# A hybrid decoder block on 8 cores: a new driver for the order of mixer and FFN work, and four rsqrt steps moved from VectorE to ScalarE

## The chip, the cores and the metric

The kernel runs on all 8 cores of one Trainium2 chip. Each core computes one of the 8 sequences; there is no communication between cores. The metric is the device time of the slowest core, in microseconds. PE is TensorE, DVE is VectorE, ACT is ScalarE, POOL is GpSimd, SP is SyncE, which issues most of the loads.

## The reference

One layer for x of shape (8, 8192, 1024), and a final RMS norm:

```python
h = rms_norm(x, norm1_g) * (1.0 + sc1) + sh1
proj = h @ w_in + b_in                       # 1024 -> 2304: q, k, v, gb, gc, xs
q, k = rope(q), rope(k)
y_attn = sliding_window_attention(q, k, v, sinks)      # window 128, 8 q heads, 2 kv heads
y_conv = gc * causal_dwconv3(gb * xs, conv_w)
y = concat(rms_norm(y_attn, ...), rms_norm(y_conv, ...))
x = x + g1 * (y @ w_o)
h = rms_norm(x, norm2_g) * (1.0 + sc2) + sh2
u = h @ w_up                                 # 1024 -> 2 * 2816
gate, val = u[..., :2816], u[..., 2816:]
f = silu(causal_dwconv3(gate, ffn_conv_w, ffn_conv_b)) * val
x = x + g2 * (f @ w_down)
return rms_norm(x, final_norm_g)
```

Up to the first norm's modulation everything is float32; the matmuls take bfloat16 operands here and accumulate in float32.

## The kernel before, in words

A core's sequence is cut into 16 chunks of 512 tokens. Python generators write each chunk's work: `mixer(c)` (line 524) and `ffn(c)` (line 735). `Sched.op` (line 65) appends every operation to the list of its engine in the order of recording and adds the semaphore waits that its tiles ("cells") need. Each engine then works its list off strictly in that order, so an operation that waits holds up all that was recorded behind it on its engine, whichever generator it came from.

**mixer(c)**, in order: the rotary angles (six DVE steps into `sb_cosT`, `sb_sinT` by two ACT sines); a norm (`norm_to_hT`, line 492: four ACT squares, a short DVE chain, four `sb_xn` scalings, 32 PE transposes, 32 ACT evictions to `sb_hTm`); the input projection in 21 steps (`win_mm`, `win_ev`, `win_ss`: 17 tiles of 8 matmuls `sb_hTm,sb_wsi` and 4 small ones for v), with the short convolution on DVE and ACT; rotary in 5 steps (`rope_mm` is one permutation matmul from `sb_qkraw`, `rope_ev` three DVE operations, four for k, which goes to `sb_kz`); the rsqrt over the convolution group on a 128x512 tile (lines 625 to 635: `sb_rc_v`, `sb_rstd_c`, `sb_rc_t`), then four products into `sb_yT`; attention for 4 query blocks (`a_scores` with the exponential to `sb_pT` on ACT, `a_pv`, `a_norm` to `sb_yat`, `a_yn` to `sb_ynb`, `a_tr`, `a_ev`); the output projection (8 steps of 8 matmuls with `sb_Wo_sb`, added to `sb_xin`); and a second norm, whose 32 evictions fill `sb_hTf`.

**ffn(c)**, in order: 22 up steps. Step j does 16 matmuls `sb_hTf,sb_wsu` (gate and value) into banks 0 and 1 or, for odd j, 2 and 3; `up_e1` (ACT copy with scale to `sb_a1b`, two wide and two tiny DVE operations, a copy to `sb_gcar`) and `up_e2` (ACT Silu, DVE product to `sb_fT`). Step j's matmuls need the banks that `up_e2` of step j-2 frees. Then 176 down matmuls `sb_wdn,sb_fT` in two halves of 22 x 4 over banks 0 to 3, with four adds to `sb_xin` after each half; then the final norm (four ACT squares, a short DVE chain, four wide DVE products) and the output and next input DMAs on POOL. There is one `sb_hTf`, so mixer(k) may fill it only when the up matmuls of chunk k-1 are done.

**The driver** (lines 804 to 848) interleaves the recording of ffn(c) and mixer(c+1): each `yield` gives a cost, and the generator whose clock is behind is advanced. `stream_f` divides costs by TF = 160; `stream_m` starts mixer(k) at k - 1 + DELTA and spreads it over MSPAN. `mixer(0)` runs alone ahead of the loop, ffn(15) has no mixer beside it, so 15 FFN chunks have a mixer chunk in them.

## Time and profile before

| | |
|---|---|
| runs of the kernel before | 4523.02 and 4345.59 us, median 4434.3 |
| the profiled execution | 4346.84 us, span of its slowest core 4345.3 us |
| spans of the 8 cores | 4331.3 to 4345.3 us |
| mean granted TensorE clock | 0.881 to 0.884 of full speed |
| PE, DVE, ACT busy | 71%, 51%, 34% of the span |
| from the first transposes of the second norm in the second chunk to those in the fifteenth | 3150.56 us for 13 chunks, 242.35 us each |

The engines' shares are averages over stages with different limits. The whole time is about 15 chunks of 242 us, the mixer of the first chunk and the start-up ahead of them, and one FFN chunk alone at the end, so a change of one microsecond in a chunk moves the result by fifteen.

### The profile page before, as it was taken

To read this page: it belongs to the slowest core of one execution; us is meant where nothing else is said; L and a number is where in the kernel's file an instruction comes from. 1 tells how busy PE (TensorE), PEld (TensorE's weight loads), DVE (VectorE), ACT (ScalarE), POOL (GpSimd) and SP (SyncE) were. 2 spreads that over 40 slices of the span, in tenths; PEclk is the share of its full clock that TensorE was granted. 3 is DMA by queue.
4 is the path that set the end of the run, shared out by engine and by line. 5 is a ranking of instruction groups with operands and counts; after the bars stand their busy time and mean duration, and the time that the engine had idled before them with its cause. 6 is when DMAs were issued, how large, how long until landed. Compare 5 with 4: busy or idle time off the path is not lost.

```text
span 4345.3 us, 53531 instructions; the slowest of 8 cores (4331.3 to 4345.3 us)
## 1 busy us (share of the span) xinstructions
PE 3068.9 (71%) x15101; PEld 1373.2 (32%) x15396; DVE 2226.2 (51%) x5171; ACT 1490.9 (34%) x2915; POOL 65.1 (1%) x99
## 2 busy tenths in 40 slices
PE   0100677777888777777878787777778787777787
PEld 0000233333333333333333333333333333333333
DVE  0012446464645556564645455565646455564644
ACT  0001252433334342434333343424333342424331
POOL 0000000000000000000000000000000000000000
PEclk9655889998989999999999899989989898988998
DMA  8973122423333242424233242424233332424233
GB/s 120 140 162 116 54 101 79 137 91 127 113 100 133 70 148 67 148 84 132 101 125 118 77 148 68 148 76 138 92 122 113 97 133 66 150 72 132 90 114 108
DMA packets 208814, 479.73 MB, mean 110 GB/s; under 512 B 23200, under 2 KB 113824, under 8 KB 208032
## 3 DMA queue, kind: packets, MB, share of 16 engines
q1 hardware_dynamic: 182960, 376.16, 26.2%
q0 software_dynamic: 25568, 100.15, 10.0%
q8 instruction: 133, 2.18, 0.2%
q14 instruction: 153, 1.25, 0.1%
HBM read 465.73 MB, written 55.57 MB: 120 GB/s over the span
## 4 chain that ended last, share of the span: by engine, by line
PE 45%; DVE 24%; ACT 12%; issue 11%; DMA 5%; another core or an unknown queue 2%; SPq 1%; DVEq 1%; ACTq 0%; POOL 0%; POOLq 0%
PE ps L256 44%; DVE sb_a1b L281 6%; ACT sb_a1b L269 3%; DVE sb_fT L272 3%; ACT sb_hTm L269 3%; ACT sb_hTf L269 2%; ACT sb_cbuf L269 2%; DMA sb_fT<-w_down 2%; DVE sb_t L272 2%; DVE sb_xin L281 1%; PE ps L259 1%; DMA sb_xin<-ada_w 1%; SPq L290 1%; DVE sb_cbuf L281 1%
## 5 line engine op out<-in xcount | busy, mean ns | idle before, releaser
L256 PE MATMUL ps<-sb_hTf,sb_wsu 128*128 128x512 bf16 x5505 | 1365.2, 398 | 452.0 <-DVE sb_fT L272 281.1
L256 PEld LDWEIGHTS ps<-sb_hTf,sb_wsu 128*128 128x128 bf16 x5632 | 553.1, 101 | 1210.8 <-issue 670.1
L256 PE MATMUL ps<-sb_wdn,sb_fT 128*128 128x512 bf16 x2751 | 698.1, 398 | 66.2 <-DVE sb_fT L272 49.5
L281 DVE SCALAR_TENSOR_TENSOR sb_a1b<-ps,sb_fcw,sb_a1b 128x511 f32<-128x511 f32 x704 | 525.7, 747 | 49.6 <-ACT sb_a1b L269 11.9
L256 PE MATMUL ps<-sb_hTm,sb_wsi 128*128 128x512 bf16 x2130 | 493.5, 380 | 12.8 <-ACT sb_hTm L269 6.5
L272 DVE TENSOR_TENSOR sb_fT<-sb_a1b,ps 128x512 bf16<-128x512 f32 x352 | 241.0, 685 | 468.8 <-ACT sb_a1b L269 429.9
L269 ACT ACTIVATE sb_a1b<-sb_a1b 128x512 f32<-128x512 f32 x352 | 221.8, 630 | 562.5 <-DVE sb_a1b L281 556.2
L256 PEld LDWEIGHTS ps<-sb_wdn,sb_fT 128*128 128x128 bf16 x2816 | 280.9, 102 | 410.0 <-issue 135.2
L272 DVE TENSOR_TENSOR sb_xin<-sb_xin,ps 128x512 f32<-128x512 f32 x256 | 165.2, 683 | 468.3 <-PE ps L256 468.3
L256 PEld LDWEIGHTS ps<-sb_hTm,sb_wsi 128*128 128x128 bf16 x2176 | 212.7, 98 | 262.9 <-issue 11.8
L259 PE MATMUL ps<-sb_ident_b,sb_xn 128*128 128x128 bf16 x1024 | 83.5, 231 | 277.7 <-DVE sb_xn L276 277.7
L269 ACT ACTIVATE sb_a1b<-ps,sb_fcb,sb_fcw 128x512 f32<-128x512 f32 x352 | 271.2, 770 | 1.4 <-PE ps L256 1.4
L269 ACT ACTIVATE sb_cbuf<-sb_xin 128x1024 bf16<-128x1024 f32 x128 | 135.2, 1056 | 391.3 <-DVE sb_xin L272 385.7
L269 ACT ACT_TABLE_LOAD x35 | 44.9, 1283 | 596.3 <-DVE sb_cbuf L278 313.9
L256 PE MATMUL ps<-sb_Wo_sb,sb_yT 128*128 128x512 bf16 x994 | 239.2, 381 | 1.6
L256 PE MATMUL ps<-sb_qr,sb_kz 128*128 128x512 bf16 x254 | 116.2, 457 | 139.0 <-ACT sb_pT L269 102.3
L269 ACT ACTIVATE sb_hTf<-ps,sb_modc,sb_a2c 128x128 bf16<-128x128 bf16 x512 | 180.6, 545 | 95.7 <-PE ps L259 95.7
L269 ACT ACTIVATE sb_hTm<-ps,sb_modc,sb_a1c 128x128 bf16<-128x128 bf16 x512 | 185.6, 500 | 76.1 <-PE ps L259 76.0
L281 DVE SCALAR_TENSOR_TENSOR sb_a1b<-sb_gcar,sb_fcw,sb_a1b 128x2 f32<-128x2 f32 x704 | 154.7, 220 | 73.8 <-DVE sb_a1b L281 0.9
L269 ACT ACTIVATE sb_pT<-ps 128x512 bf16<-128x512 f32 x254 | 141.6, 595 | 100.2 <-PE ps L256 99.6
L259 PEld LDWEIGHTS ps<-sb_ident_b,sb_xn 128*128 128x128 bf16 x1024 | 72.0, 104 | 307.1 <-issue 286.1
L256 PEld LDWEIGHTS ps<-sb_Wo_sb,sb_yT 128*128 128x128 bf16 x1024 | 100.7, 98 | 121.8 <-issue 3.6
(98 smaller groups left out, 2158.0 us busy)
## 6 DMA issues: line engine op xcount, KB each, us to landing
sb_wsu<-ws_bf SPq DMA_DIRECT2D x352, 512.0 KB, 3.6
sb_wdn<-wdn_bf SPq DMA_DIRECT2D x704, 128.0 KB, 2.1
sb_wsi<-ws_bf SPq DMA_DIRECT2D x144, 512.0 KB, 3.4
sb_xin<-x POOLq DMA_DIRECT2D x32, 1024.0 KB, 7.5
out<-sb_xin POOLq DMA_DIRECT2D x32, 1024.0 KB, 5.1
sb_xin<-ada_w POOLq DMA_DIRECT2D x6, 2048.0 KB, 25.8
sb_fT<-w_down SPq DMA_DIRECT2D x22, 512.0 KB, 3.7
ws_bf<-w_up_l POOLq DMA_DIRECT2D x5, 2048.0 KB, 80.9
```

What stands on the lines that cost most here:

```text
L256: Sx.op(PE, lambda e: e.matmul(out, lhsT=lhsT, rhs=rhs, start=start, stop=stop), r, w)
L259: Sx.op(PE, lambda e: e.transpose(out, in_, ident_b[:]), list(r) + [("ident_b",)], w)
L269: Sx.op(ACT, lambda e: e.activation(out=out, in_=in_, func=func, **kw), r, w)
L272: Sx.op(eng or DVE, lambda e: e.tensor_tensor(out=out, in0=in0, in1=in1, op=op), r, w)
L281: Sx.op(DVE, lambda e: e.scalar_tensor_tensor(out=out, in0=in0, scalar=scalar, in1=in1, op0=op0, op1=op1), r, w)
L290: return Sx.op(q, lambda e: e.dma_start(out=out, in_=in_), r, w, dsem=sem, group=group)
```

## The change

Five edits. (1) The driver keeps explicit states for the two generators: an FFN chunk may start when its mixer chunk has been recorded, a mixer chunk when the FFN chunk two before it has been, and the mixer's second norm waits, in the order of recording, for `up_done` of the chunk before. DELTA goes from 0.10 to 0.20 and MSPAN from 0.84 to 0.78, and the clocks restart at every chunk instead of running on. (2) In the wide rsqrt, the two squarings and the two steps 1.5 - 0.5x go from DVE to ACT, with the constant 1.5 in a new tile `sb_c15` (shown as `sb_c`). (3) In rotary, the product with the cosine is recorded one step earlier, beside the permutation matmul, and alternates between the tiles `t1` and `ang` (`sb_rc_v`). (4) POOL gets the flag by which an engine waits for its own earlier results. (5) Three POOL helpers are defined that nothing calls.

```diff
@@ -167,7 +167,7 @@
         PE = Sx.neweng("pe", False)
         ACT = Sx.neweng("act", True)
         DVE = Sx.neweng("dve", True)
-        POOL = Sx.neweng("pool", False)
+        POOL = Sx.neweng("pool", True)
         SP = Sx.neweng("sp", False)
 
         ps = [stack.enter_context(nc.psum_tensor(f"ps{i}", [128, 512], F32)) for i in range(8)]
@@ -251,6 +251,7 @@
         halfpi = sb("halfpi", [128, 1])
+        c15 = sb("c15", [128, 1])
...
@@ -279,6 +280,18 @@
+        def ptt(out, in0, in1, op, r, w):
+            Sx.op(POOL, lambda e: e.tensor_tensor(out=out, in0=in0, in1=in1, op=op), r, w)
...
@@ -352,6 +365,7 @@
         vmemset(halfpi[:], math.pi / 2, [("halfpi",)])
+        vmemset(c15[:], 1.5, [("c15",)])
...
@@ -609,16 +623,20 @@
                 bank = rp_next()
                 info[("r", a)] = bank
                 mm(ps[bank][:, :], rperm_b[:], qkraw[:, a, :], True, True, [("rperm_b",), ("qkraw", a)], [("ps", bank)])
+                tq = t1 if a % 2 == 0 else ang
+                tq_cell = ("t1",) if a % 2 == 0 else ("rc",)
+                vtt(tq[:], qkraw[:, a, :], cosT[:], ALU.mult, [("qkraw", a), ("cosT",)], [tq_cell])
 
             def rope_ev(a):
                 bank = info[("r", a)]
-                vtt(t1[:], qkraw[:, a, :], cosT[:], ALU.mult, [("qkraw", a), ("cosT",)], [("t1",)])
+                tq = t1 if a % 2 == 0 else ang
+                tq_cell = ("t1",) if a % 2 == 0 else ("rc",)
                 vtt(t2[:], ps[bank][:, :], sinT[:], ALU.mult, [("ps", bank), ("sinT",)], [("t2",)])
                 if a < 4:
-                    vtt(qr[:, a, :], t1[:], t2[:], ALU.add, [("t1",), ("t2",)], [("qr", a, qb) for qb in range(4)])
+                    vtt(qr[:, a, :], tq[:], t2[:], ALU.add, [tq_cell, ("t2",)], [("qr", a, qb) for qb in range(4)])
                 else:
-                    vtt(kz[sK][0][0:64, :], t1[0:64, :], t2[0:64, :], ALU.add, [("t1",), ("t2",)], [("kz", sK, 0)])
-                    vtt(kz[sK][1][64:128, :], t1[64:128, :], t2[64:128, :], ALU.add, [("t1",), ("t2",)], [("kz", sK, 1)])
+                    vtt(kz[sK][0][0:64, :], tq[0:64, :], t2[0:64, :], ALU.add, [tq_cell, ("t2",)], [("kz", sK, 0)])
+                    vtt(kz[sK][1][64:128, :], tq[64:128, :], t2[64:128, :], ALU.add, [tq_cell, ("t2",)], [("kz", sK, 1)])
 
             yield from staged(5, [rope_mm, rope_ev], 1.8)
 
@@ -627,10 +645,10 @@
             vts(rstd_c[:].bitcast(I32), rc_v[:].bitcast(I32), -0.5, 1597463007.0, ALU.mult, ALU.add, rw, rw)
             yield 1.2
             for _ in range(2):
-                vtt(rc_t[:], rstd_c[:], rstd_c[:], ALU.mult, rw, rw)
+                act(rc_t[:], rstd_c[:], AF.Square, rw, rw)
                 vtt(rc_t[:], rc_t[:], rc_v[:], ALU.mult, rw, rw)
                 yield 1.2
-                vts(rc_t[:], rc_t[:], -0.5, 1.5, ALU.mult, ALU.add, rw, rw)
+                act(rc_t[:], rc_t[:], AF.Identity, rw + [("c15",)], rw, bias=c15[:, 0:1], scale=-0.5)
                 vtt(rstd_c[:], rstd_c[:], rc_t[:], ALU.mult, rw, rw)
                 yield 1.2
             for cc in range(4):
@@ -730,6 +748,7 @@
 
             yield from staged(8, [wo_mm, wo_ev], 2.2)
 
+            yield ("need_up_done", c - 1)
             yield from norm_to_hT(slot, hTf, "hTf", a2c, sh2, ("a2c",), ("modc",), [4, 7, 5, 6], junk_m, ("cbuf", 1))
 
         def ffn(c):
@@ -769,6 +788,7 @@
                 vtt(fT[:, j, :], a1b[s2][:], ps[bvv][:, :], ALU.mult, [("a1b", s2), ("ps", bvv)], [("fT", j)])
 
             yield from staged(NJ, [up_mm, up_e1, up_e2], 4.3)
+            yield ("up_done", c)
             for ph in range(2):
                 for j in range(NJ):
                     wd_ = wd_next()
@@ -803,23 +823,12 @@
 
         TF = 160.0
         TM = 152.0
-        DELTA = 0.10
-        MSPAN = 0.84
+        DELTA = 0.20
+        MSPAN = 0.78
 
         def drain(gen):
             for _ in gen:
                 pass
-
-        def stream_f():
-            for c in range(NCH):
-                for cost in ffn(c):
-                    yield cost / TF
-
-        def stream_m():
-            for k in range(1, NCH):
-                yield ("start", k - 1 + DELTA)
-                for cost in mixer(k):
-                    yield cost / TM * MSPAN
 
         for half in range(2):
             load_x(0, half)
@@ -828,24 +837,43 @@
             for half in range(2):
                 load_x(1, half)
         drain(mixer(0))
-        gf, gm = stream_f(), stream_m()
-        tf = tm = 0.0
-        df = dm = False
-        while not (df and dm):
-            if not dm and (df or tm <= tf):
+        f_c, f_gen, f_cum, f_done = 0, None, 0.0, -1
+        m_k, m_gen, m_cum, m_done = 1, None, 0.0, 0
+        f_up_done, m_wait_up = -1, None
+        while f_c < NCH or m_k < NCH:
+            f_ok = f_c < NCH and (f_gen is not None or m_done >= f_c)
+            m_ok = m_k < NCH and (m_gen is not None or f_done >= m_k - 2)
+            if m_wait_up is not None:
+                if f_up_done >= m_wait_up:
+                    m_wait_up = None
+                else:
+                    m_ok = False
+            tf_ = f_c + min(f_cum / TF, 0.999)
+            tm_ = (m_k - 1 + DELTA) + MSPAN * min(m_cum / TM, 0.999)
+            if m_ok and (not f_ok or tm_ <= tf_):
+                if m_gen is None:
+                    m_gen, m_cum = mixer(m_k), 0.0
                 try:
-                    it = next(gm)
+                    it = next(m_gen)
                     if isinstance(it, tuple):
-                        tm = max(tm, it[1])
+                        m_wait_up = it[1]
                     else:
-                        tm += it
+                        m_cum += it
                 except StopIteration:
-                    dm = True
+                    m_done, m_k, m_gen, m_cum = m_k, m_k + 1, None, 0.0
+            elif f_ok:
+                if f_gen is None:
+                    f_gen, f_cum = ffn(f_c), 0.0
+                try:
+                    it = next(f_gen)
+                    if isinstance(it, tuple):
+                        f_up_done = it[1]
+                    else:
+                        f_cum += it
+                except StopIteration:
+                    f_done, f_c, f_gen, f_cum = f_c, f_c + 1, None, 0.0
             else:
-                try:
-                    tf += next(gf)
-                except StopIteration:
-                    df = True
+                raise RuntimeError("pipeline driver deadlock")
 
         fin = [(s, s.count) for pair in sem_out for s in pair if s.count > 0]
```

How the order moves. **PE around the boundary of FFN chunk 3 and FFN chunk 4**: down matmuls of the old chunk (`sb_wdn`), transposes of the second norm (`sb_xn`), up matmuls of the new one (`sb_hTf,sb_wsu`), transposes of the next mixer's first norm (also `sb_xn`), first input projection (`sb_hTm`). Before:

```order
L256 MATMUL ps<-sb_wdn,sb_fT 128x512 x8
L259 MATMUL ps<-sb_ident_b,sb_xn 128x128 x8
L256 MATMUL ps<-sb_wdn,sb_fT 128x512 x20
L256 MATMUL ps<-sb_hTf,sb_wsu 128x512 x112
L259 MATMUL ps<-sb_ident_b,sb_xn 128x128 x16
L256 MATMUL ps<-sb_hTf,sb_wsu 128x512 x16
L259 MATMUL ps<-sb_ident_b,sb_xn 128x128 x8
L256 MATMUL ps<-sb_hTf,sb_wsu 128x512 x16
L259 MATMUL ps<-sb_ident_b,sb_xn 128x128 x8
L256 MATMUL ps<-sb_hTf,sb_wsu 128x512 x16
L256 MATMUL ps<-sb_hTm,sb_wsi 128x512 x24
```

And after the change:

```order
L257 MATMUL ps<-sb_wdn,sb_fT 128x512 x8
L260 MATMUL ps<-sb_ident_b,sb_xn 128x128 x8
L257 MATMUL ps<-sb_hTf,sb_wsu 128x512 x160
L260 MATMUL ps<-sb_ident_b,sb_xn 128x128 x8
L257 MATMUL ps<-sb_hTf,sb_wsu 128x512 x16
L260 MATMUL ps<-sb_ident_b,sb_xn 128x128 x16
L257 MATMUL ps<-sb_hTf,sb_wsu 128x512 x16
L260 MATMUL ps<-sb_ident_b,sb_xn 128x128 x8
L257 MATMUL ps<-sb_hTf,sb_wsu 128x512 x16
L257 MATMUL ps<-sb_hTm,sb_wsi 128x512 x24
```

The 20 down matmuls between the last transposes and the first up step are gone; 13 up steps instead of 10 stand ahead of the first input projection. 9 steps instead of 10 are mixed with the projection, and the last two, which stood among the rotary steps, are no longer there: rotary follows the last up step. In both orders three groups of 8 down matmuls stand between the four groups of transposes. From the last transposes of attention (`sb_ynb`) to the first of the second norm stand 84 down matmuls, where 92 stood.

**PE at the end of the same chunk's up steps**, after the change (`sb_qkraw` is rotary, `sb_qr,sb_kz` and `sb_maskb` are scores):

```order
L257 MATMUL ps<-sb_hTf,sb_wsu 128x512 x16
L257 MATMUL ps<-sb_qkraw,sb_rperm_b 128x512 x5
L257 MATMUL ps<-sb_wdn,sb_fT 128x512 x24
L257 MATMUL ps<-sb_qr,sb_kz 128x512
L257 MATMUL ps<-sb_maskb,sb_ident_b 128x512
```

Before, an up step stood after the second and the last rotary step, and the scores followed with no down matmul ahead of them. 24 down matmuls are now recorded here.

**DVE at the same place**, after the change, from the fourth rotary head's cosine product on (the last product of the FFN's up part is the `sb_fT` row):

```order
L273 TENSOR_TENSOR sb_rc_v<-sb_qkraw,sb_cosT 128x512
L273 TENSOR_TENSOR sb_fT<-sb_a1b,ps 128x512
L273 TENSOR_TENSOR sb_t<-ps,sb_sinT 128x512
L273 TENSOR_TENSOR sb_qr<-sb_rc_v,sb_t 128x512
L273 TENSOR_TENSOR sb_t<-sb_qkraw,sb_cosT 128x512
L273 TENSOR_TENSOR sb_t<-ps,sb_sinT 128x512
L273 TENSOR_TENSOR sb_kz<-sb_t 64x512 x2
L279 TENSOR_SCALAR sb_rc_v<-ps 128x512
L279 TENSOR_SCALAR sb_rstd_c<-sb_rc_v 128x512
L273 TENSOR_TENSOR sb_rc_t<-sb_rc_t,sb_rc_v 128x512
L273 TENSOR_TENSOR sb_rstd_c<-sb_rstd_c,sb_rc_t 128x512
```

Nine rotary operations stand between the last `sb_gcar` and this `sb_fT`. Before, the last `up_e1` came in the middle of the rsqrt, with all of rotary ahead of it. **On ACT** the four moved steps now stand ahead of the first exponentials:

```order
L270 ACTIVATE sb_a1b<-sb_a1b 128x512
L270 ACTIVATE sb_rc_t<-sb_rstd_c 128x512
L270 ACTIVATE sb_rc_t<-sb_rc_t,sb_c 128x512
L270 ACTIVATE sb_rc_t<-sb_rstd_c 128x512
L270 ACTIVATE sb_rc_t<-sb_rc_t,sb_c 128x512
L270 ACTIVATE sb_pT<-ps 128x512 x8
```

Before, the last `sb_a1b` was followed directly by `sb_pT`.

## Rows read from the trace of the kernel before

**Rows 1.** The page, part 1: busy time and share of the span.

```profile
PE 3068.9 (71%) x15101; PEld 1373.2 (32%) x15396; DVE 2226.2 (51%) x5171; ACT 1490.9 (34%) x2915; POOL 65.1 (1%) x99
```

**Rows 2.** PE's waits over eight chunks (1515.9 to 3458 us): total, times, longest.

```profile
PE ps L256 <- DVE sb_fT L272: 164.8, 77, 8.4
PE ps L256 <- DVE sb_gcar L284: 77.3, 19, 9.6
PE ps L256 <- ACT sb_pT L269: 55.4, 30, 8.4
PE ps L259 <- DVE sb_ynb L281: 34.4, 8, 4.9
```

**Rows 3.** Busy time of one chunk by stage; after the span: PE, PEld, DVE, ACT.

```profile
1504.14:1582.44 78.30, 54.47 (x264) 24.98 (x269) 42.60 (x95) 45.31 (x101) 3.45 (x5) 0.89 0.46 152
1582.44:1654.74 72.30, 67.18 (x327) 30.77 (x332) 40.73 (x88) 23.28 (x38) 0.00 (x0) 1.00 0.38 132
1654.74:1679.63 24.89, 11.36 (x41) 3.95 (x40) 22.33 (x42) 5.77 (x9) 0.00 (x0) 0.83 0.14 48
1679.63:1746.88 67.25, 57.38 (x298) 25.82 (x305) 30.59 (x97) 18.44 (x36) 0.00 (x0) 0.91 0.21 60
```

**Rows 4.** Timeline of PE in that chunk: start, us, instructions, [idle before].

```profile
1667.01 3.12 PE L256 MATMUL ps<-sb_hTf,sb_wsu 128*128 128x512 bf16 x8 [3.57 <-DVE sb_fT L272]
1680.37 0.59 PE L256 MATMUL ps<-sb_qr,sb_kz 128*128 128x512 bf16 x1 [8.36 <-ACT sb_pT L269]
1721.38 1.89 PE L256 MATMUL ps<-sb_wdn,sb_fT 128*128 128x512 bf16 x8
1723.10 1.89 PE L256 MATMUL ps<-sb_Wo_sb,sb_yT 128*128 128x512 bf16 x8
```

**Rows 5.** Timeline of DVE, first up steps of the next chunk.

```profile
1776.02 0.69 DVE L272 TENSOR_TENSOR sb_fT<-sb_a1b,ps 128x512 bf16<-128x512 f32 x1 [1.91 <-ACT sb_a1b L269]
1779.76 0.69 DVE L272 TENSOR_TENSOR sb_fT<-sb_a1b,ps 128x512 bf16<-128x512 f32 x1 [0.63 <-ACT sb_a1b L269]
```

**Rows 6.** Timeline of PE, an earlier chunk with nine lone up steps.

```profile
778.73 0.61 PE L259 MATMUL ps<-sb_ident_b,sb_xn 128*128 128x128 bf16 x8
853.14 1.89 PE L256 MATMUL ps<-sb_hTm,sb_wsi 128*128 128x512 bf16 x8
```

**Rows 7.** Timeline of DVE, rotary and rsqrt in the chunk of rows 3.

```profile
1656.78 0.68 DVE L272 TENSOR_TENSOR sb_fT<-sb_a1b,ps 128x512 bf16<-128x512 f32 x1
...
1659.80 0.68 DVE L272 TENSOR_TENSOR sb_t<-sb_qkraw,sb_cosT 128x512 f32<-128x512 bf16 x1
...
1661.98 0.69 DVE L272 TENSOR_TENSOR sb_t<-sb_qkraw,sb_cosT 128x512 f32<-128x512 bf16 x1
...
1669.20 0.68 DVE L272 TENSOR_TENSOR sb_t<-sb_qkraw,sb_cosT 128x512 f32<-128x512 bf16 x1
...
1672.02 0.69 DVE L278 TENSOR_SCALAR sb_rc_v<-ps 128x512 f32<-128x512 f32 x1
...
1673.35 0.69 DVE L272 TENSOR_TENSOR sb_rc_t<-sb_rstd_c 128x512 f32<-128x512 f32 x1
```

**Rows 8.** Timeline of ACT, last Silu of the chunk to the first exponentials.

```profile
1678.33 1.28 ACT L269 ACT_TABLE_LOAD   x1
1679.63 1.08 ACT L269 ACTIVATE sb_pT<-ps 128x512 bf16<-128x512 f32 x2
```

**Rows 9.** Tiles sb_rc_t, sb_yat and sb_cosT, 1500 to 1800 us: ns min/median/max.

```profile
L272 DVE TENSOR_TENSOR sb_rc_t<-sb_rstd_c x2: 691/691/691, 1673.3 to 1679.1; 128x512 f32<-128x512 f32 x2
L278 DVE TENSOR_SCALAR sb_rc_t<-sb_rc_t x2: 418/422/426, 1677.8 to 1680.7; 128x512 f32<-128x512 f32 x2
L269 ACT ACTIVATE sb_cbuf<-sb_yat x4: 629/629/630, 1687.1 to 1705.3; 128x512 bf16<-128x512 f32 x4
L269 ACT ACTIVATE sb_cosT<-sb_cbuf,sb_halfpi x2: 721/722/722, 1549.5 to 1792.9; 128x512 f32<-128x512 f32 x2
```

**Rows 10.** Timeline of PE, a late chunk where down matmuls already stand here.

```profile
3849.52 0.58 PE L256 MATMUL ps<-sb_wdn,sb_fT 128*128 128x512 bf16 x1 [5.16 <-DVE sb_fT L272]
3859.42 0.59 PE L256 MATMUL ps<-sb_wdn,sb_fT 128*128 128x512 bf16 x1 [6.79 <-DVE sb_fT L272]
```

**Rows 11.** Timeline of ACT at the chunk boundary: the 32 evictions of the second norm.

```profile
1747.59 11.29 ACT L269 ACTIVATE sb_hTf<-ps,sb_modc,sb_a2c 128x128 bf16<-128x128 bf16 x32 [5.36 <-PE ps L259]
```

7 lines of the change are left out of this document (added).

## The prediction

> **What bounds the kernel now.** I read the shares of the engines first: PE is busy 71% of the span, DVE 51%, ACT 34% [rows 1]. No engine is full, so I took PE's waits [rows 2]. PE waits for DVE products of the FFN (`sb_fT`, 164.8 us in eight chunks), for DVE at the start of a chunk (`sb_gcar`, 77.3), for the exponentials (55.4) and for `sb_ynb` (34.4). These are 41 us a chunk, and the question is which stage they lie in. So I cut one chunk at four marks: T, the first transposes of the second norm; W, the first input projection; R, the first rotary matmul; X, the first exponential [rows 3]. It takes 78.30 + 72.30 + 24.89 + 67.25 = 242.74 us, near the mean of 242.35. What to see in the table:
>
> - T to W: PE is busy 54 of 78 us. Ten up steps run with no projection to fill PE.
> - W to R: PE 67 of 72 us. PE is the bound.
> - R to X: DVE 22.3 of 24.9 us, PE 11.4. DVE is the bound, and the two long PE waits (3.57 and 8.36 us) are here [rows 4].
> - X to T: PE 57 of 67 us; the down matmuls fill most of it.
>
> **Part 1, the driver: T to W, +11.2 us a chunk.** The order puts 13 up steps ahead of the projection instead of 10, the norm and the angles being unchanged. A lone up step takes 3.74 us, the spacing of two `sb_fT` products [rows 5]. That is a loop of ACT copy, DVE, Silu, DVE, a little longer than the 3.44 us that PE needs for 16 matmuls at full clock (1.72 us for 8, the spacing of two groups [rows 4]). So 3 x 3.74 = 11.2. From below: a chunk with nine lone steps has T to W in 853.14 - 778.73 = 74.4 us [rows 6] against 78.3 with ten, 3.9 a step; PE's own 3.44 is the floor, 10.3. From above, a step of 3.44 with one wait for `sb_fT` of the mean length, 164.8 / 77 = 2.1 us [rows 2], is 5.6, together 16.8. The loop's own spacing is the row of the same operation, so I keep 3.74.
>
> At T the 20 down matmuls behind the last transposes are gone. That cover hid ACT, which needs 11.29 us for the 32 evictions [rows 11]. PE has 4 groups of transposes of 0.61 us [rows 6] and 3 groups of down matmuls of 1.72, 7.6 us, and then waits some 3 to 4 us for `sb_hTf`. I cost this at nothing in T to W, since e1 of the first up step comes behind the final norm's ACT squares, which are queued behind the same evictions in both orders. If that cover is false, it costs up to those 4 us.
>
> **Part 2, W to R, -3.7 us.** Nine up steps instead of ten are mixed with the projection. PE is the bound there, so the step takes its 3.44 us with it, and 0.3 of the stage's 5 us of idle. Bounds: -3.1, if a new wait opens at the small v matmuls; -7.2, a tenth of the stage.
>
> **Part 3, R to X: 24.9 becomes 23.9, -1.0 us.** This is where one would look for the gain, because two up steps (6.9 us of PE) leave the stage and 24 down matmuls (5.2 us) enter it. But the stage is DVE's. Its time before [rows 7]: a rotary head 2.19 (1659.80 to 1661.98), the fifth 2.82 (1669.20 to 1672.02), `sb_fT` and an `up_e1` 3.02 (1656.78 to 1659.80), the two steps that start the rsqrt 1.33. Five heads 11.6, three FFN blocks 9.1, 1.33 and two rsqrt steps 1.40 make 23.4, and with the table load and its gap 1.3 [rows 8] 24.7: it closes.
>
> After the change: 0.4 us left of the step before, five heads 11.6, one full FFN block 3.02, the last `sb_fT` alone 0.6, the rsqrt's start 1.33. Together 16.9. Then the chain on two engines up to its second ACT step 1.5 - 0.5x. Squares on ACT are 0.63 (a square of the same shape, [rows 9]), products on DVE 0.69, 1.5 - 0.5x on ACT 0.72 by the nearest activation with a bias tile. Sum 2 x (0.63 + 0.69 + 0.72) + 0.69 = 4.8, and seven hand-overs at 0.1 to 0.2 us, 0.9: 5.7. The exponentials are queued on ACT behind it, so the table load follows: 16.9 + 5.7 + 1.3 = 23.9. Within it PE waits about 9 us for the last `sb_fT`, since nine rotary operations stand ahead of it, before bank 3 is free for the fourth down matmul, and again for the first exponentials. A late chunk that already has down matmuls here shows the pattern: waits of 5.16 and 6.79 us in front of single down matmuls [rows 10]. Bounds: 22.6, if the hand-overs hide; 26.3, if each costs 0.5 us.
>
> The rows speak for and against the offload: ACT squares in 629 ns where DVE took 691, but 1.5 - 0.5x goes from 422 to about 722 [rows 9]. All told the chain gets 0.4 us longer, 1.3 with hand-overs, while DVE loses 2.2 us of work a chunk that no other DVE work is waiting to use. The Trainium skill (ScalarE: Activation LUTs, Rules for kernel authors) says that adds and multiplies belong on VectorE rather than ScalarE. By it the stage would keep its chain on DVE and end 1.3 us earlier, so that the offload costs about 20 us over fifteen chunks; the sum here has that cost in it already, by the rows.
>
> **Part 4, X to T, -1.7 us.** Attention's four blocks move at the pace of DVE and ACT, with a PE wait of about 4.3 us for the last `sb_ynb` (34.4 / 8, [rows 2]), and the few down matmuls more or less that lie between them do not change that. Behind it PE is the bound and has 84 down matmuls instead of 92: 1.7. Bounds: 0, if the second norm's transposes then wait for `sb_xn` (32 down matmuls stand in front of them, not 36); -3.4, if the clock of this stage, 0.91 of full speed, also recovers by as much again.
>
> **Small edits.** The rotary cosine product one step earlier does not shorten a stage that DVE fills; it is at most 5 gaps of 0.2 us where DVE waits for the matmul, 0 is taken. The POOL flag changes nothing, as POOL only issues DMAs; its output and input transfers stay where they are in ffn, and mixer(k) starts later, not earlier, after them. SP's weight loads follow the same order of use; the longest run of down matmuls becomes 32, shorter than the 36 before. mixer(0) and ffn(15) are as before, but for about 1 us in the first rsqrt.
>
> **Sum.** 11.2 - 3.7 - 1.0 - 1.7 = +4.8 us a chunk. Times 15: +72 us. The profiled execution was 4346.8 us, so 4419 us, 1.7% more. The median of the two runs shown (4434.3) has a run of 4523 in it; I compare with the profiled execution. A change under 2%, 87 us, counts as none.
>
> **Rivals.**
>
> (a) *Lone up steps are dearer, slower by over 2%.* The place is T to W. The three more lone steps are recorded among the final norm's and the angles' work, where one more DVE operation ahead of `sb_fT` breaks the two-bank loop. The price is the middle of 3.74 and 5.6, 4.7 us a step: 3 x 0.96 = 2.9 more, +7.7 us a chunk, +115, 4462 us; at 5.6 it is 4503. It decides from +5.8 a chunk, that is a lone step at 4.1 us. For it: 3.9 by [rows 6], and the 77.3 us of `sb_gcar` waits, 9.7 a chunk, show how little it takes at the start of a chunk. Against it: the loop of [rows 5] repeats at 3.74.
>
> (b) *The down matmuls do hide rotary and rsqrt.* If PE did its 24 down matmuls in R to X while DVE worked, and X to T shrank by the whole 5.2 us, and the early cosine products took 4 us out of the stage, the sum would be 11.2 - 3.7 - 5.0 - 5.2 = -2.7 a chunk, 4306 us; if lone steps also cost only PE's 3.44 (-0.9) and 3.4 of the 5 us of idle in W to R went, -7 a chunk, 4242 us. For it: the longest single wait of the chunk, 8.36 us, has no down matmul ahead of it today. Against it: [rows 10].
>
> (c) *The new driver gives nearly the same interleave and the time stays*, 4347 +- 15 us: the gains and losses of the four stages cancel, as the chunks with nine and with ten lone steps now take the same time within their scatter.
>
> **Chances.** Forecast 0.45, (a) 0.30, (b) 0.15, (c) 0.10. Of (b) about 0.10 is past 2%; of the forecast's own range (4370 to 4450) about 0.04 is past 4434. Faster 0.10, same 0.56, slower 0.34. The range 4300 to 4490 takes (b)'s milder form, (c), the forecast and most of (a); it leaves out the stronger form of (b) and the far end of (a).
>
> **What would show it.** 160 up matmuls from the boundary with T to W near 89 us; W to R near 69; R to X near 24, with PE waiting about 9 us for `sb_fT` ahead of the fourth down matmul and about 5 for `sb_pT`; X to T near 65.5; a PE wait of about 3 us for ACT `sb_hTf` at each boundary, which today is absent; period 247 us. R to X at 18 us or less, or T to W under 84, would prove me wrong on the side of faster; T to W over 92 on the other.

## The result, and the profile after

The changed kernel takes 4402.8 us, the median of 12 runs (4392.3 to 4586.2). In some executions of any of these kernels the cores of one die get a lower clock and take longer; the ratios leave these out, and where a median holds them the lowest run is given. The ratio to the kernel before, both on one chip, is 1.0122 [1.0109, 1.0136]: 1.2% slower. The forecast was 4419 us and a change too small to count. The profiled execution has a span of 4400.2 us.

The page of the changed kernel, part 1, against [rows 1]: ACT is busy 48 us more, DVE 32 us less; PE's rows can't be compared to the last digit, as the trace before lacks some of its matmuls.

```profile
PE 3181.4 (72%) x15396; PEld 1400.3 (32%) x15396; DVE 2194.5 (50%) x5108; ACT 1539.0 (35%) x2979; POOL 65.1 (1%) x99
```

One chunk of the changed kernel at the marks T, W, R, X of [rows 3] (window, us, then busy time and count of PE, PEld, DVE, ACT and POOL, PE's clock, DMA share, GB/s):

```profile
1767.87:1857.20 89.33, 65.56 (x298) 28.44 (x297) 50.62 (x113) 49.72 (x107) 3.42 (x5) 0.85 0.43 144
1857.20:1927.10 69.90, 64.41 (x317) 29.31 (x316) 38.06 (x82) 22.01 (x36) 0.00 (x0) 0.99 0.38 130
1927.10:1949.70 22.60, 11.35 (x34) 3.89 (x32) 17.90 (x31) 5.84 (x8) 0.00 (x0) 0.77 0.12 36
1949.70:2014.23 64.53, 56.66 (x300) 25.48 (x301) 27.77 (x92) 18.26 (x37) 0.00 (x0) 0.92 0.20 61
```

One chunk scatters by a few us, so what follows goes by means over 13 or 14 chunks of the slowest core of each profiled execution, where nothing else is said. The forecast's row stands on the one chunk of [rows 3], whose T to W is 2 us longer than the mean; so the last two rows compare the changes:

| us | T to W | W to R | R to X | X to T | period |
|---|---|---|---|---|---|
| before | 76.3 | 73.6 | 24.5 | 68.0 | 242.4 |
| forecast | 89.5 | 68.6 | 23.9 | 65.5 | 247.5 |
| after | 89.2 | 69.2 | 22.7 | 65.2 | 246.3 |
| change, forecast | +11.2 | -3.7 | -1.0 | -1.7 | +4.8 |
| change, measured | +12.9 | -4.4 | -1.8 | -2.8 | +3.9 |

Each stage moved the way that was forecast, each by 0.7 to 1.7 us more than forecast, and the errors partly cancel; 3.9 us a chunk times 15 is 59 us, and the profiled executions differ by 55. (Over all eight cores the period goes from 242.4 to 245.9.) PE's waits over eight chunks of the changed kernel, beside [rows 2] (some left out):

```profile
PE ps L257 <- DVE sb_fT L273: 142.6, 66, 5.1
PE ps L257 <- DVE sb_gcar L297: 64.8, 8, 8.2
PE ps L257 <- ACT sb_pT L270: 47.1, 32, 5.3
PE ps L257 <- ACT sb_hTf L270: 21.6, 8, 2.7
```

The stage that the offload touches, R to X, on PE (start, us, instructions, [idle before]; some rows left out):

```profile
1931.75 0.38 PE L257 MATMUL ps<-sb_qkraw,sb_rperm_b 128*128 128x512 bf16 x1 [3.84 <-DVE sb_t L273]
...
1937.75 7.43 PE L257 MATMUL ps<-sb_wdn,sb_fT 128*128 128x512 bf16 x21 [2.13 <-DVE sb_fT L273]
...
1945.66 0.38 PE L257 MATMUL ps<-sb_maskb,sb_ident_b 128*128 128x512 bf16 x1
1950.49 0.59 PE L257 MATMUL ps<-sb_qr,sb_kz 128*128 128x512 bf16 x1 [4.45 <-ACT sb_pT L270]
...
1953.71 0.66 PE L257 MATMUL ps<-sb_Vaug,sb_pT 128*128 128x65 bf16 x16
```

and on ACT:

```profile
1930.80 0.63 ACT L270 ACTIVATE sb_a1b<-sb_a1b 128x512 f32<-128x512 f32 x1 [2.44 <-DVE sb_a1b L282]
1943.06 0.63 ACT L270 ACTIVATE sb_rc_t<-sb_rstd_c 128x512 f32<-128x512 f32 x1 [11.63 <-DVE sb_rstd_c L279]
1944.58 0.72 ACT L270 ACTIVATE sb_rc_t<-sb_rc_t,sb_c 128x512 f32<-128x512 f32 x1 [0.89 <-DVE sb_rc_t L273]
1946.19 0.63 ACT L270 ACTIVATE sb_rc_t<-sb_rstd_c 128x512 f32<-128x512 f32 x1 [0.89 <-DVE sb_rstd_c L273]
1947.71 0.72 ACT L270 ACTIVATE sb_rc_t<-sb_rc_t,sb_c 128x512 f32<-128x512 f32 x1 [0.89 <-DVE sb_rc_t L273]
1948.45 1.28 ACT L270 ACT_TABLE_LOAD   x1
1949.75 1.08 ACT L270 ACTIVATE sb_pT<-ps 128x512 bf16<-128x512 f32 x2
```

Read the two together: both score tiles were there at about 1946.0 (1945.66 + 0.38), but ACT first finishes its fourth rsqrt step (1948.43), then loads the exponentials' table, then starts `sb_pT` at 1949.75. It had been idle for 11.63 us before the chain.

### The profile page after: what moved, and what is told of

It reads as the page before. It is cut to its first block, busy times and chain, and to the rows that moved or that the text cites. A ratio compares the mean times of both kernels' runs of the same rounds, so it can differ in the third digit from the quotient of the medians.

```text
span 4400.2 us, 53988 instructions; the slowest of 8 cores (4381.1 to 4400.2 us)
## 1 busy us (share of the span) xinstructions
PE 3181.4 (72%) x15396; PEld 1400.3 (32%) x15396; DVE 2194.5 (50%) x5108; ACT 1539.0 (35%) x2979; POOL 65.1 (1%) x99
## 4 chain that ended last, share of the span: by engine, by line
PE 48%; DVE 20%; ACT 11%; issue 10%; DMA 5%; another core or an unknown queue 2%; SPq 1%; DVEq 1%; ACTq 0%; POOL 0%; POOLq 0%
PE ps L257 47%; DVE sb_a1b L282 6%; ACT sb_a1b L270 3%; DVE sb_fT L273 3%; ACT sb_hTm L270 2%; ACT sb_hTf L270 2%; DMA sb_fT<-w_down 2%; PE ps L260 1%; DVE sb_xin L282 1%; ACT sb_cbuf L270 1%; DVE sb_t L273 1%; SPq L303 1%; DMA sb_xin<-ada_w 1%; DVE sb_rs_t L273 1%
## 5 line engine op out<-in xcount | busy, mean ns | idle before, releaser
L257 PE MATMUL ps<-sb_hTf,sb_wsu 128*128 128x512 bf16 x5632 | 1432.5, 410 | 411.7 <-DVE sb_fT L273 230.7
L257 PEld LDWEIGHTS ps<-sb_hTf,sb_wsu 128*128 128x128 bf16 x5632 | 565.5, 103 | 1211.0 <-issue 695.8
L257 PE MATMUL ps<-sb_wdn,sb_fT 128*128 128x512 bf16 x2816 | 760.4, 422 | 36.8 <-DVE sb_fT L273 32.9
L257 PEld LDWEIGHTS ps<-sb_wdn,sb_fT 128*128 128x128 bf16 x2816 | 294.7, 106 | 424.0 <-issue 174.1
L260 PE MATMUL ps<-sb_ident_b,sb_xn 128*128 128x128 bf16 x1024 | 85.2, 235 | 267.9 <-DVE sb_xn L277 267.8
L257 PE MATMUL ps<-sb_qr,sb_kz 128*128 128x512 bf16 x254 | 106.5, 419 | 96.8 <-ACT sb_pT L270 90.4
L260 PEld LDWEIGHTS ps<-sb_ident_b,sb_xn 128*128 128x128 bf16 x1024 | 74.4, 106 | 303.2 <-issue 284.1
L279 DVE TENSOR_SCALAR sb_rs_v<-sb_stt_ 128x1 f32<-128x1 f32 (+1 forms) x112 | 18.0, 161 | 301.9 <-ACT sb_cbuf L270 174.5
```

The costliest lines, as they stand in the source:

```text
L257: Sx.op(PE, lambda e: e.matmul(out, lhsT=lhsT, rhs=rhs, start=start, stop=stop), r, w)
L260: Sx.op(PE, lambda e: e.transpose(out, in_, ident_b[:]), list(r) + [("ident_b",)], w)
L279: Sx.op(DVE, lambda e: e.tensor_scalar(out=out, in0=in0, scalar1=s1, scalar2=s2, op0=op0, op1=op1), r, w)
```

## Experiments

The sum had come out; whether each part had, the time can't say. I split the change first, then worked on the place that the split named. In the first runs N is the forecast's working (the driver costs time, the offload adds to it), O its rival that the offload is neutral or helps. "First exponential" is the first `sb_pT` of a chunk, "first denominator" the first `sb_den`, "last up matmul" the end of the last `sb_hTf,sb_wsu`.

**Driver only.** The changed kernel with the four steps back on DVE and rotary as before.

```diff
-                act(rc_t[:], rstd_c[:], AF.Square, rw, rw)
+                vtt(rc_t[:], rstd_c[:], rstd_c[:], ALU.mult, rw, rw)
...
-                act(rc_t[:], rc_t[:], AF.Identity, rw + [("c15",)], rw, bias=c15[:, 0:1], scale=-0.5)
+                vts(rc_t[:], rc_t[:], -0.5, 1.5, ALU.mult, ALU.add, rw, rw)
```

> The changed driver with its new numbers (0.20, 0.78), but rsqrt wholly on VectorE and rotary as before. Theory N (the driver's numbers cost the time, and the offload adds to it, because the exponentials are queued on ACT behind the second 1.5 - 0.5x): the first exponential comes about 19.9 us after the first rotary matmul instead of 22.6, DVE reaches the first attention denominator about 2.4 us earlier, 15 x 2.4 = 36 us off the changed kernel's 4403, so 4367, T to W 89 and W to R 69 as in the changed kernel. Rival O (the offload is neutral or helps, all the loss is the driver's): 4403 or more, R to X 22 or more.

Measured: 4345.6 us, ratio 1.0002 [0.9984, 1.0020]. Stages 88.7, 69.0, 19.6, 65.0; period 242.35, that of before. The driver costs nothing, so both theories had it too slow: N by 21 us, O by 57. R to X is 3.1 us shorter than in the changed kernel. This kernel differs from the changed one in rotary too; from the first rotary matmul to the start of `sb_rc_v` it takes 15.84 us, with the two rotary tiles 14.69. So the early cosine products, which the forecast took at nothing, take 1.15 us out of that stretch, and the 3.9 us between the two kernels are what the offload costs less what rotary gives; no run has the new driver with the two tiles, late rotary and rsqrt on DVE. In its ACT and DVE timelines one sees why:

```profile
1928.17 1.28 ACT L270 ACT_TABLE_LOAD   x1 [14.55 <-PE ps L257]
1929.47 1.08 ACT L270 ACTIVATE sb_pT<-ps 128x512 bf16<-128x512 f32 x2
```

```profile
1925.08 0.69 DVE L279 TENSOR_SCALAR sb_rc_v<-ps 128x512 f32<-128x512 f32 x1
...
1931.45 0.69 DVE L273 TENSOR_TENSOR sb_rstd_c<-sb_rstd_c,sb_rc_t 128x512 f32<-128x512 f32 x1
...
1934.90 0.42 DVE L273 TENSOR_TENSOR sb_den<-ps,sb_esink 128x4 f32<-128x4 f32 x2
```

The chain on DVE runs to 1932.14, and the table load does not wait for it: it goes when the scores are there. The exponentials run beside the chain. In the changed kernel they run behind it, and PE waits longer for them; here its wait and what follows are:

```profile
1930.21 0.38 PE L257 MATMUL ps<-sb_qr,sb_kz 128*128 128x512 bf16 x1 [1.69 <-ACT sb_pT L270]
...
1931.99 0.66 PE L257 MATMUL ps<-sb_Vaug,sb_pT 128*128 128x65 bf16 x16
```
PE's waits for `sb_pT` in eight chunks:

```profile
PE ps L257 <- ACT sb_pT L270: 23.7, 32, 1.7
```

That is 2.9 us a chunk less than the 47.1 above. The chain itself is hardly longer on two engines: 7.06 us from the start of `sb_rc_v` to the end of the last `sb_rstd_c` here, 7.49 there (1941.74 to 1949.23).

**Offload only, old driver.** The same two lines in the kernel before.

> The kernel before, with only the two squarings and the two steps 1.5 - 0.5x moved to ACT. Theory N: before, a whole up_e1 stands in the middle of this chain on DVE; the ACT steps wait behind it and the exponentials behind them, R to X grows by about 3.5 us, attention's denominators come 2 us later, 15 x 2 = 30 us more than 4347: 4377. Rival O (DVE bounds R to X, so 2.2 us less DVE work a chunk shows in full): 15 x 2.2 = 33 us less, 4314.

Measured: ratio 1.0095 [1.0063, 1.0127]; lowest run 4380.1, close to N's 4377, and O is out. R to X is 27.5 us against 24.5. The slowest core has a period of 245.5, but at a granted clock of 0.869; cores 0 to 3, at 0.881 to 0.884 as before, have 244.5 against 242.4. Here the offload is the only edit: 3.0 us in its stage, 2.1 us a chunk.

**Rotary only.** The early cosine product in the kernel before.

```diff
             def rope_mm(a):
+                tq = t1 if a % 2 == 0 else ang
+                tq_cell = ("t1",) if a % 2 == 0 else ("rc",)
+                vtt(tq[:], qkraw[:, a, :], cosT[:], ALU.mult, [("qkraw", a), ("cosT",)], [tq_cell])
```

> The kernel before, with only the cosine products recorded one step earlier on two tiles. Theory N: DVE is full here and does the same work, at most the PE wait of 1.30 us for the fourth permutation matmul changes: 4347 within 5 us. Rival (the product leaves the path of each head, five times 0.69 us): 52 us less, 4295.

Measured: 4344.8 us, 0.9987 [0.9977, 0.9998]. Nothing to speak of, as forecast, in the time; R to X is 0.5 us shorter (24.1).

**The new driver with the old numbers** (0.10 and 0.84; steps on DVE, rotary as before).

```diff
-        DELTA = 0.20
-        MSPAN = 0.78
+        DELTA = 0.10
+        MSPAN = 0.84
```

> The changed driver with the old numbers 0.10 and 0.84, rsqrt and rotary as before. The order of every chunk is then that of the first two chunks before (nine up steps ahead of the projection, 24 down matmuls behind the last transposes). Theory N: only the positions matter; those chunks took 243.9 and 242.4 us against a mean of 242.35, so 4347 + 15 x 0.8 = 4359. Rival (explicit dependencies and clocks that restart are what costs): as slow as the changed kernel, 4400.

Measured: 4364.4 us, 1.0040 [1.0027, 1.0053]; stages 74.4, 76.0, 26.4, 67.1. N's 4359 was 5 us short. With the old numbers the new driver costs 1.5 us a chunk, and the new numbers give that back.

**Half the offload.** The changed kernel with 1.5 - 0.5x back on DVE, the squares on ACT.

```diff
-                act(rc_t[:], rc_t[:], AF.Identity, rw + [("c15",)], rw, bias=c15[:, 0:1], scale=-0.5)
+                vts(rc_t[:], rc_t[:], -0.5, 1.5, ALU.mult, ALU.add, rw, rw)
```

> The changed kernel with only the two squarings on ACT and both steps 1.5 - 0.5x back on DVE, so that the exponentials are queued behind the second squaring, 1.9 us earlier. Theory Q: the first exponential at 20.8 us after the last up step instead of 22.6 (19.6 with all on DVE), the first denominator within 0.5 us of experiment 1, so 0.5 to 1.2 us a chunk over its 4348: 4361. Rival L (each of four ACT steps costs the same): half of the 55 us stay, 4376.

Measured: 4367.0 us, 1.0025 [1.0013, 1.0037]; R to X 20.7. The period is 243.35: of the 3.9 us by which the changed kernel is behind the driver alone, half the steps keep 1.0. Rotary is the same here as in the changed kernel, so the 2.9 us between these two are the offload's alone. In the ACT timeline of a chunk the last ACT step is now the second square:

```profile
1932.93 0.63 ACT L270 ACTIVATE sb_rc_t<-sb_rstd_c 128x512 f32<-128x512 f32 x1 [2.22 <-DVE sb_rstd_c L273]
1933.58 1.28 ACT L270 ACT_TABLE_LOAD   x1
```

It comes 2.85 us behind the first square (1930.08) and frees ACT, where the changed kernel's last step starts 4.65 us behind it (1947.71 - 1943.06). So where the last ACT step ends counts more than how many steps moved. That isn't all: see the passage on the clock below.

**The scores ahead of the chain.** The changed kernel with the first block's scores and exponentials recorded before the eight rsqrt steps; only ACT's order differs.

```diff
+            a_scores(0)
             vts(rc_v[:], ps[7][:, :], 1.0 / 512, EPS, ALU.mult, ALU.add, [("ps", 7)], [("rc",)])
...
-            yield from staged(4, [a_scores, a_pv, a_norm, a_yn, a_tr, a_ev], 2.2)
+            yield from staged(4, [a_scores_rest, a_pv, a_norm, a_yn, a_tr, a_ev], 2.2)
```

> The changed kernel (4402.8) with the first block's scores and its four exponentials recorded ahead of the eight-step rsqrt chain; PE's and DVE's order is as it was, only ACT's queue differs: table load and four exponentials stand ahead of its four rsqrt steps instead of behind them. Theory Q (ACT works strictly in order, and the loss of the changed kernel is what stands behind the moved steps in that queue): from the end of the last up matmul the first exponential comes after about 19.6 us again instead of 22.6, but now the chain stands behind four exponentials, so the first denominator comes at about 32 us behind the first rotary matmul instead of 27.1, and the period is 3 to 6 us longer than 246.3: 4450 to 4490. Rival H (the loss is the hand-over latency of eight short steps between two engines, wherever they stand in the queue): the same chain, the same period, 4395 to 4410. Rival E (the exponentials were all that mattered, and the chain has slack once they are ahead): 4345 to 4370.

Measured: 4426.3 us, 1.0139 [1.0078, 1.0200]. From the end of the last up matmul, the first exponential comes 3.2 us earlier (19.3 against 22.5), and X to T is 5.1 us longer (70.3). ACT's timeline, and the DVE steps that wait on it:

```profile
1959.06 1.28 ACT L270 ACT_TABLE_LOAD   x1 [14.02 <-PE ps L257]
1960.35 1.09 ACT L270 ACTIVATE sb_pT<-ps 128x512 bf16<-128x512 f32 x2
...
1962.76 0.62 ACT L270 ACTIVATE sb_rc_t<-sb_rstd_c 128x512 f32<-128x512 f32 x1
```

```profile
1963.49 0.69 DVE L273 TENSOR_TENSOR sb_rc_t<-sb_rc_t,sb_rc_v 128x512 f32<-128x512 f32 x1 [6.92 <-ACT sb_rc_t L270]
...
1971.68 0.42 DVE L273 TENSOR_TENSOR sb_den<-ps,sb_esink 128x4 f32<-128x4 f32 x2
```

Now the chain stands behind the exponentials: DVE waits 6.92 us, and the first denominator comes 31.0 us behind the first rotary matmul, not 27.1 (1954.25 - 1927.10; these are single chunks, the means over 14 are 30.8 and 27.4). Theory Q's two signs are right; its period (3 to 6 us more) is too high, the run gives 1.3. The ratio's interval takes in the changed kernel's 1.0122, so the time alone would not tell the two apart; the stages do. Rivals H (no change of order matters) and E (slack) are out: the first would leave the stages as they were, the second give the time of the driver alone.

**The table load taken forward.** The changed kernel with an exponential of one column ahead of the chain.

```diff
+            act(warm[:], c15[:], AF.Exp, [("c15",)], [("warm",)])
             vts(rc_v[:], ps[7][:, :], 1.0 / 512, EPS, ALU.mult, ALU.add, [("ps", 7)], [("rc",)])
```

> The changed kernel (4402.8) with one more ACT instruction per chunk: an exponential of one column, ahead of the four rsqrt steps, so that the 1.28 us table load runs in ACT's idle 11 us before the chain and not between its last step and the first score exponential (in the run with the scores ahead of the chain no second load followed the squares, so the table serves both). Theory T (the load is 1.28 of the 3.0 us by which the first exponential comes late, and PE, which waits 4.45 us for sb_pT there, gets them back): first exponential 1.3 us earlier, PE's wait near 3.2 us, period 246.3 - 1.3 = 245.0, 4383. Rival V (the first denominator and the chain set the end, and the exponentials have 1.3 us of slack): 4399 to 4405. Rival W (the whole loss was the load with what it delays twice): 4345 to 4360.

Measured: lowest 4371.2 us, 1.0049 [1.0020, 1.0078]. ACT:

```profile
1919.99 1.28 ACT L271 ACT_TABLE_LOAD   x1
1921.29 0.20 ACT L271 ACTIVATE sb_warm<-sb_c 128x1 f32<-128x1 f32 x1
1931.60 0.63 ACT L271 ACTIVATE sb_rc_t<-sb_rstd_c 128x512 f32<-128x512 f32 x1 [10.11 <-DVE sb_rstd_c L280]
...
1936.25 0.72 ACT L271 ACTIVATE sb_rc_t<-sb_rc_t,sb_c 128x512 f32<-128x512 f32 x1 [0.89 <-DVE sb_rc_t L274]
1936.87 1.07 ACT L271 ACTIVATE sb_pT<-ps 128x512 bf16<-128x512 f32 x2
```

The load is out of the way, the squares and 1.5 - 0.5x cause no second one, and the exponentials start as the last step ends. First exponential 1.4 us earlier (21.1 against 22.5 behind the last up matmul), PE's waits for `sb_pT` 36.4 us in eight chunks against 47.1, 1.3 a chunk. The period is 244.3, 2.0 less where 1.3 was expected; 0.6 of it is in T to W (88.6 against 89.2), where single chunks scatter by 3 us, and I don't explain it. Theory T's sizes fit, its sum does not: the load stands ahead of the exponentials in the driver-only kernel too (1928.17 above), so its 1.3 us can't be part of the 3.1 by which the two kernels' first exponentials differ. Is it a gain of its own, then?

**The same in the driver-only kernel** answers that (the same line added).

> The driver-only kernel (4345.6, steps on DVE) with the one-column exponential ahead of the rsqrt chain, as in the changed kernel before. Theory A (the 1.28 us load is paid by both kernels, behind the scores here, behind the last ACT step there, and is no part of the offload's cost): first exponential 1.3 us earlier (18.2 us behind the last up matmul instead of 19.5), 1.3 to 2.0 us a chunk, 4316 to 4326, ratio near 0.994. Theory B (in the driver-only kernel the path runs over DVE's chain and its four yT products to the first denominator, so the exponentials have slack, and the load counts only where ACT carries the chain): the first exponential still 1.3 us earlier, the time 4340 to 4350, ratio 1.000; then the load is part of what the offload costs.

Measured: 4344.6 us, 0.9988 [0.9961, 1.0014]. First exponential 1.1 us earlier (18.35), X to T 1.2 us longer, period 242.35 as without it: theory B. With the chain on DVE the exponentials have slack; the next step that counts is the first denominator (`sb_den`), and DVE comes to it straight from its four `sb_yT` products. In the changed kernel DVE waits for it instead:

```profile
1949.33 2.74 DVE L282 SCALAR_TENSOR_TENSOR sb_yT<-sb_yconv,sb_gconv,sb_rstd_c 128x512 bf16<-128x512 f32 x4
1954.25 0.16 DVE L273 TENSOR_TENSOR sb_den<-ps,sb_esink 128x4 f32<-128x4 f32 x1 [2.18 <-PE ps L257]
```

The time from the start of `sb_rc_v` to the first `sb_den` orders all five kernels as their periods do (means over 14 chunks; us):

| | `sb_rc_v` to `sb_den` | DVE idle before `sb_den` | first `sb_pT` to first `sb_Vaug` matmul | period |
|---|---|---|---|---|
| driver only | 9.85 | 0 | 2.52 | 242.35 |
| driver only, load early | 9.86 | 0 | 2.52 | 242.3 |
| half the offload | 10.3 | 0.5 | 3.3 | 243.35 |
| offload, load early | 10.8 | 0.4 | 3.35 | 244.3 |
| offload (changed kernel) | 12.7 | 2.3 | 4.07 | 246.3 |

Of the 2.8 us between the first and the last row, 0.4 is the longer chain (7.09 and 7.51 us) and 2.3 DVE's wait. The load costs 1.9 of it, but only where ACT carries the chain.

**The clock behind the wait.** The third column holds no work that the edits moved. Between the first `sb_pT` and the first `sb_Vaug` matmul, which the denominator needs, PE restarts and does four matmuls of scores and mask and four down matmuls. In the driver-only chunk it restarts at 1930.21 behind 1.69 us of idle and reaches `sb_Vaug` 1.78 us later; in the changed kernel it restarts at 1950.49 behind 4.45 us and needs 3.22. The granted clock over these matmuls is full in the first and half in the second, so it is TensorE's two levels, 2.4 and 1.2 GHz:

```profile
1930.20:1932.50 2.30, 2.29 (x25) 1.23 (x26) 1.99 (x4) 1.44 (x3) 0.00 (x0) 1.00 0.00 0
```

```profile
1950.49:1953.70 3.21, 3.21 (x8) 1.12 (x9) 1.58 (x3) 1.53 (x3) 0.00 (x0) 0.52 0.00 0
```

The kernel with half the offload has both kinds of chunk, with the same recorded order. Two of them, the restart to `sb_Vaug` and then X to T, first behind 2.61 us of idle, then behind 3.82:

```profile
2178.53:2180.31 1.78, 1.78 (x9) 0.71 (x10) 1.68 (x4) 1.43 (x3) 0.00 (x0) 1.00 0.00 0
2662.27:2665.64 3.37, 3.37 (x9) 1.09 (x10) 2.81 (x5) 1.54 (x3) 0.00 (x0) 0.50 0.02 5
2177.78:2240.48 62.70, 55.23 (x301) 25.08 (x301) 28.73 (x94) 18.14 (x36) 0.00 (x0) 0.95 0.22 63
2661.53:2728.22 66.69, 57.51 (x301) 25.75 (x302) 28.82 (x94) 18.47 (x36) 0.00 (x0) 0.90 0.20 59
```

Over 14 chunks of each of the eight cores (112 a kernel), sorted by the clock at this place ("full" is up to 2.6 us from the first `sb_pT` to the first `sb_Vaug`, "half" 3.8 us or more; the rest lie between), R to T is:

| R to T, us (chunks) | all | full | half |
|---|---|---|---|
| driver only | 84.6 | 84.6 (111) | none |
| half the offload | 85.2 | 83.9 (47) | 86.3 (35) |
| offload, load early | 86.6 | 84.1 (10) | 87.2 (35) |
| offload (changed kernel) | 87.7 | none | 87.7 (107) |

PE's idle before the restart is 1.7 us in the driver-only chunks, 2.5 and 2.8 in the full-clock chunks of the next two kernels, 3.8 and 4.1 in their half-clock ones, 4.9 in the changed kernel. Where the clock stays full, the chunks with steps on ACT take no longer than those of the driver alone, though their exponentials come 1.2 to 1.7 us later; one has to grant them the two rotary tiles. Where it falls, they take 2.4 to 3.1 us more than the full-clock chunks of the same kernel. So of the 3.1 us between 84.6 and 87.7 the greater part comes with the clock: the moved steps make the exponentials late, PE idles longer, and comes back at half speed. This is a comparison of chunks, not an experiment that sets the clock, and the changed kernel has no full-clock chunk to show the rest by. The other 0.5 us of the period, in T to W and W to R, I have not traced.

**Rotary ahead of the last up steps.** This asks whether the offload still costs when the chain ends before the scores are there. The driver-only kernel, with the five rotary steps recorded in the input projection (each a few steps behind its tile) and the rsqrt chain ahead of the down matmuls:

```diff
-            yield from staged(21, [win_mm, win_ev, win_ss], 2.2)
...
-            yield from staged(5, [rope_mm, rope_ev], 1.8)
+            rope_at = {5: 0, 8: 1, 11: 2, 14: 3, 17: 4}
+            for t_, cost_ in enumerate(staged(21, [win_mm, win_ev, win_ss], 2.2)):
+                if t_ - 1 in rope_at:
+                    rope_ev(rope_at[t_ - 1])
+                if t_ in rope_at:
+                    rope_mm(rope_at[t_])
+                yield cost_
+
+            yield 10.8
```

> Experiment 1's kernel (changed driver, rsqrt on VectorE), with the five rotary heads recorded among the projection's steps 5 to 18, where PE is the bound and DVE has some 30 us free; all else stands where it stood. Theory D (DVE's queue between the last up_e1 and the scores is what the stage from the last up step to the first exponential costs): that stage falls from 19.6 to about 11.5 us, the projection stage grows by 1 to 3 us, 15 x 6 = 90 us less than 4348: 4258. Rival (DVE's work counts wherever it stands): 4348.

Measured: 4267.2 us, 0.9789 [0.9766, 0.9812]. From here on the second and third stage are cut at the end of the last up matmul (E), since R has moved: T to W 88.8, W to E 71.2, E to X 13.8, X to T 63.4, period 237.2; the driver alone has E to X 19.5. Theory D fits, with 4258 forecast; the stage shrank by 5.7 us, not 8. **The same with the offload and the two rotary tiles:**

> The changed kernel, with the same early rotary, its rsqrt steps still on ACT. Theory Q (the offload costs because the exponentials and their table load are queued behind its last ACT step; with rotary gone from in front, the chain starts 10 us earlier and ends beside the 24 down matmuls): only the table load of 1.3 us is still exposed, 15 x 1.3 = 20 us over experiment 5, 4278. Rival L (the hand-overs between engines cost their time wherever the chain stands): 3.9 us a chunk as before, 4316.

Measured: 4244.0 us, 0.9742 [0.9726, 0.9757], period 235.6. Faster, where both theories had it slower. That run changed two things. **The same with the two rotary tiles, rsqrt on DVE** tells them apart:

> The kernel with the early rotary embedding (4244.0 with the rsqrt steps on ACT and two rotary tiles that alternate), with the four rsqrt steps put back on DVE and nothing else changed. It has in common with the 4267.2 kernel the DVE chain, with the 4244.0 kernel the two rotary tiles. Theory O (offload helps once no exponential stands behind it, since DVE, not ACT, is the busier engine there): 4260 to 4267. Rival T (the gain between those two kernels was that of the second rotary tile, and the offload is worth nothing there): 4240 to 4248. Half and half would be 4255.

Measured: 0.9704 [0.9648, 0.9759], which takes in the 0.9742 with the offload; its lowest run is 4228.7, the profiled one, its median 4241.6. Stages 88.8, 70.2, 13.5, 63.1, period 235.5, the same to 0.1 us as with the offload. Theory T: the second rotary tile gives 1.6 us a chunk here (1.1 over all eight cores), the offload 0.0. (The lowest runs of the two, 4228.7 and 4240.2, differ all the same; in the profiles that is ahead of the chunks, where the first transposes start at 417 and 426 us in the median core. Two other kernels that were measured together with the slower one, at 425 and 426, start as late.) The chain has left the path, as the timelines of DVE, ACT and PE show:

```profile
1871.81 0.69 DVE L273 TENSOR_TENSOR sb_rstd_c<-sb_rstd_c,sb_rc_t 128x512 f32<-128x512 f32 x1
```

```profile
1872.56 1.28 ACT L270 ACT_TABLE_LOAD   x1 [7.90 <-PE ps L257]
```

```profile
1865.66 6.38 PE L257 MATMUL ps<-sb_wdn,sb_fT 128*128 128x512 bf16 x21 [0.84 <-DVE sb_fT L273]
1871.88 0.38 PE L257 MATMUL ps<-sb_qr,sb_kz 128*128 128x512 bf16 x1
```

It runs beside 21 down matmuls and ends at 1872.50, when the first scores are there. PE then waits 1.7 us for `sb_pT` and restarts at full clock in all 112 chunks, with the offload and without. **With the table load taken forward too:**

> The kernel with the early rotary embedding, two rotary tiles and the rsqrt steps on DVE (lowest 4228.7, ratio to the kernel before 0.970), with the same small exponential ahead of the first block's scores. There PE waits 1.69 us for sb_pT twice a chunk (23.7 us in 8 chunks for all such waits), the first of them while the table loads. If the load is on PE's path: 1.3 us a chunk less, 19 us less than without it, ratio 0.966. Rival: the down matmuls that follow are late for DVE anyway and take it back: ratio 0.970.

Measured: 0.9708 [0.9637, 0.9779], lowest 4226.3. The waits for `sb_pT` fall (13.5 us in eight chunks of core 5, 23.7 without it), the time does not: the rival. There the load is not on the path.

**The final norm later.** A second idea, on the other large wait: PE waits 8 us a chunk for `sb_gcar` while DVE does the final norm of the chunk before. In the driver-only kernel the final norm was cut into pieces and recorded in the up steps of the next chunk.

```diff
+            for cost_ in staged(NJ, [up_mm, up_e1, up_e2], 4.3):
+                if prev_fin is not None:
+                    next(prev_fin, None)
+                yield cost_
```

> Experiment 1's kernel, with the final norm of a chunk (four ACT squares, the short chain, four wide DVE products, output and input DMAs) recorded in pieces among the first seven up steps of the next chunk. It asks what the wait of 8 us for sb_gcar at each chunk's start is worth. Theory D (the wait is DVE and ACT order): PE no longer waits there, the seven steps get about 3 us longer together, 15 x 5 = 75 us less than 4348: 4273. Rival (the work lands on the same loop, or the next input arrives too late for the mixer's squares): 4348 or more.

Measured: 4378.9 us, 1.0051 [1.0033, 1.0069]. The wait went (66.7 to 7.0 us in eight chunks) and came back elsewhere: the output is stored later, so the next input is loaded later, and ACT waits for it; then PE waits for the Silu that is queued behind.

```profile
1826.83 1.06 ACT L270 ACTIVATE sb_cbuf<-sb_xin 128x1024 bf16<-128x1024 f32 x1 [7.54 <-DMA sb_xin<-x]
```

```profile
1832.78 2.72 PE L257 MATMUL ps<-sb_hTf,sb_wsu 128*128 128x512 bf16 x6 [11.51 <-DVE sb_fT L273]
```

**The same, tighter, on the early-rotary kernel,** with DELTA 0.24 and MSPAN 0.75:

> The kernel of the run before last with the rotary embedding and convolution ahead of the last up steps and the four rsqrt steps on ACT (4244.0), and with the final norm of the earlier chunk cut into pieces that are recorded inside the up steps: squares at steps 1 and 2, reciprocal square roots and first output tile at step 3, the rest to step 6; the driver's numbers are 0.24 and 0.75. Theory P (the 8 us wait of PE for sb_gcar in each chunk comes from the DVE work of the final norm, and the input tiles are loaded early enough as long as the pieces end by the sixth step): the wait for sb_gcar is gone, ACT does not wait for the load of sb_xin, the period falls by 4 to 5 us, 4244 - 15 x 4.5 = about 4177. Rival L: what the late final norm cost in the run before (ACT 7.5 us behind the load of sb_xin, PE 11.5 us behind sb_fT) comes back at this place too: 4244 or more. Rival S: the pieces only move DVE's work to where the up evictions wait for it: 4230 to 4260 with up waits for a1 in place of those for sb_gcar.

Measured: 4277.2 us, 0.9790 [0.9729, 0.9851], slower than the 4244.0 without it. The two ratios' intervals overlap; the period, 237.7 against 235.6, shows it. No wait for the load. In eight chunks PE's waits for `sb_gcar` fell and those for `sb_fT` grew by the same (86.6 and 147.6 us in the kernel without it):

```profile
PE ps L257 <- DVE sb_fT L273: 196.3, 92, 9.3
PE ps L257 <- DVE sb_gcar L297: 37.0, 45, 2.5
```

That is rival S. The numbers of the driver were changed with it, so how much each did stays open.

## Why the prediction was right in its sum and wrong in its cause

**Part 1, T to W.** Forecast +11.2, measured +12.4 with the driver alone (88.7 - 76.3). Not all of that is three steps: three of the chunks before have nine lone steps (72.9 to 74.4 us), the others ten (77.1 in the mean). Against those with ten the three steps and the boundary cost 11.6, 3.9 a step; from the new driver's nine (74.4, old numbers) to its thirteen it is 14.3, 3.6 a step. So the 3.74 holds, with the boundary's changes in it, and the rest of the 12.4 is the mean that it is compared with. The `sb_hTf` wait of 2.7 us at the boundary came as said.

**Part 2, W to R.** Forecast -3.7, measured -4.6.

**Part 3, R to X.** This step failed. Its total came out well (forecast 23.9, measured 22.7, which is its lower bound, 22.6). By parts: up to the rsqrt 15.6 was forecast and 14.7 measured, because of the cosine products that "Small edits" took at 0 (15.8 without them); from there to X 8.3 was forecast and 8.0 measured. So the length of the path over ACT was right. (PE's wait of about 9 us for `sb_fT` came in three parts, 3.84 and 1.62 us for rotary's `sb_t` ahead of the last two permutation matmuls and 2.13 us for `sb_fT`; that for `sb_pT` is 4.45 where about 5 was said.) But the prediction priced the offload by the length of the chain: "the stage would keep its chain on DVE and end 1.3 us earlier, so that the offload costs about 20 us over fifteen chunks". With the chain on DVE the stage ends 3.1 us earlier, even with rotary's 1.15 us against it, because X then does not wait for the chain at all: the exponentials have nothing but the scores and their table load ahead of them. The chain is only 0.4 us longer on two engines. The second half of the cost is a term that the sum did not have: PE's longer wait for these exponentials brings its clock down, 2.4 to 3.1 us of R to T where that happens, 0 where it does not. I had written that the exponentials are queued on ACT behind it, and had not asked what they would wait for if the chain were not in their queue. The driver gives -4.9 us here (19.6 - 24.5), not the -2.3 that remain when the forecast's own 1.3 is taken off. In the kernel before, the first exponential stood behind a Silu of the FFN, which waited for DVE's rotary and rsqrt work:

```profile
1677.68 0.63 ACT L269 ACTIVATE sb_a1b<-sb_a1b 128x512 f32<-128x512 f32 x1 [7.27 <-DVE sb_a1b L281]
```

The new order has no up step there and frees the exponentials of it; the offload puts its own steps into the same place in the queue.

**Part 4, X to T.** Forecast -1.7, measured -3.0 with the driver alone. The lower bound, -3.4, named the clock of this stage, and it did rise: from 0.92 before to 0.95 with the driver alone, over the eight cores (0.92 in the changed kernel). How much of the stage's gain that is, the runs do not separate.

**The sum.** The forecast was +3.5 for the driver and +1.3 for the offload. Measured: 12.4 - 4.6 - 4.9 - 3.0 = -0.1 for the driver and +3.9 for the offload with rotary. Two errors of 3.6 and 2.6 us, of opposite sign; that the sum came within 1 us a chunk is luck. Reading the time alone, one would have put the loss down to the three lone up steps, and undone the half that does no harm.

**The rule.** The Trainium skill (ScalarE: Activation LUTs, Rules for kernel authors) has adds and multiplies on VectorE. That comes out right here in sign, but by the queue and PE's clock behind it, not by the rate: the same offload costs 3.9 us a chunk (2.1 in the kernel before) with the exponentials right behind it, and 0.0 with 21 down matmuls beside it.

**Rivals.** (a) asked for +7.7 a chunk, with lone steps 0.96 us dearer; they are dearer by 0.2 at most. (b)'s sum has -5.0 in R to X, which makes 19.9, though the sign given for it was 18 or less; and 62 in X to T. The driver alone gets 19.6 and 65.0: (b) is right in the first term, and the offload hid it. (c), the same time for another order, is the driver alone (1.0002 [0.9984, 1.0020]), for the reason that (c) gave: the stages cancel.

**The bound of "no change".** The text held that a change under 2%, 87 us, counts as none. The runs that the ratio uses agree within 0.1% before and 0.3% after, and 1.2% stands clear of that. The forecast's own +72 us was a forecast of slower; the step that turned it into "none" ("A change under 2%, 87 us, counts as none") was wrong by these runs.

## What to carry to other kernels

When work moves to an in-order engine that looks idle, price it by what is recorded behind it there: when that would start without it, and when it can start with it. The length of the moved chain says little; the end of its last step on that engine, with any table load behind it, against the arrival of the next user's data says more. Then look at what the longer wait does to TensorE's granted clock on its return; here that was the larger part. And split a change before explaining its time: here the sum was right within 20 us and both its parts were wrong. To gain time, take the shared step off the path altogether: rotary ahead of the last up steps gave 2 to 3% where the offload lost 1.2%.

## What was not expected of the hardware

Squares and scaled copies after an exponential load no second table on ACT, so one tiny exponential moves the 1.28 us load to a place where ACT is idle. And a longer wait of PE is paid twice: behind 4.45 us the granted clock is 0.52 of full speed over the next 3.2 us (matmuls of 128x512 at 0.63 us), behind 1.69 us it is 1.00 (0.38 us). X to T of the changed and the driver-only kernel differ by 0.2 us all the same, because the two start it with different work done: in the driver-only kernel DVE's chain is still running at X and the first denominator comes 6.1 us behind X, in the changed kernel 4.7. Only chunks of one kernel, sorted by the clock, show the price.
